# Moving the places of attention, layer-norm, mixing and gating steps between the half items of a two-layer trunk

**Trace summary.** The page is one execution under the profiler, slowest core; times in us unless marked ns, Lnnn a source line. Parts: engine busy times, 40 slices in busy tenths (PEclk is TensorE's granted clock), DMA queues, the critical chain, the costliest instruction groups (busy, mean ns, idle before and its releaser), DMA issues.

```text
span 258.0 us, 4462 instructions
## 1 busy us (share of the span) xinstructions
PE 250.2 (97%) x1658; PEld 224.5 (87%) x1658; DVE 197.6 (77%) x411; ACT 158.2 (61%) x301; POOL 25.5 (10%) x53
## 2 busy tenths in 40 slices
PE   7999999999999999999999999999999999999991
PEld 6889998899878788887888999999989999987880
DVE  2978999998997899748668708399897879872754
ACT  5868794787428863746376737458778666660231
POOL 3007140001010000010200000030003000100021
PEclk9999999999999999999999999999999999999999
DMA  7999979450444566545547960816254341010004
GB/s 232 391 395 335 316 248 330 159 165 0 163 165 156 187 239 234 174 151 166 167 158 243 336 237 3 290 43 207 113 168 163 115 155 58 31 53 0 4 1 163
DMA packets 22453, 44.59 MB, mean 173 GB/s; under 512 B 1056, under 2 KB 1568, under 8 KB 22432
## 3 DMA queue, kind: packets, MB, share of 16 engines
q1 hardware_dynamic: 21424, 42.60, 48.4%
q10 hardware_dynamic: 864, 1.19, 1.3%
q0 software_dynamic: 144, 0.52, 0.5%
HBM read 43.26 MB, written 1.05 MB: 172 GB/s over the span
## 4 chain that ended last, share of the span: by engine, by line
PE 85%; DVE 6%; issue 2%; POOL 1%; DMA 1%; ACT 1%; POOLq 0%; DVEq 0%; ACTq 0%
PE products L1095 12%; PE products L1099 12%; PE products L1097 12%; PE products L1136 11%; PE products L1137 11%; PE products L1139 11%; PE turned L1025 3%; PE products L1117 3%; PE attended L1180 3%; DVE w_lo L816 2%; PE products L1128 1%; DMA hn<-in_x_turned 1%; PE scores L1157 1%; PE scores L1159 1%; PE scores L1158 1%
## 5 line engine op out<-in xcount | busy, mean ns | idle before, releaser
L816 DVE TENSOR_TENSOR w_lo<-w_raw,w_hi 128x1024 fp32r<-128x1024 f32 x74 | 88.9, 1225 | 6.9 <-ACT w_hi L668 6.1
L668 ACT CAST w_hi<-w_raw 128x1024 fp32r<-128x1024 f32 x74 | 75.6, 1047 | 24.5 <-PE products L1099 9.2
L1095 PE MATMUL products<-hnT_hi,w_hi 128*128 128x256 f32 x288 | 82.4, 286 | 0.0
L1099 PE MATMUL products<-hnT_hi,w_lo 128*128 128x256 f32 x288 | 81.5, 283 | 0.0
L1097 PE MATMUL products<-hnT_lo,w_hi 128*128 128x256 f32 x288 | 81.5, 283 | 0.0
L1095 PEld LDWEIGHTS products<-hnT_hi,w_hi 128*128 128x128 f32 x288 | 55.2, 192 | 0.6 <-DVE w_lo L816 0.4
L1097 PEld LDWEIGHTS products<-hnT_lo,w_hi 128*128 128x128 f32 x288 | 55.2, 192 | 0.0
L1099 PEld LDWEIGHTS products<-hnT_hi,w_lo 128*128 128x128 f32 x288 | 55.2, 192 | 0.0
L724 ACT ACTIVATE probs<-probs,least 128x128 f32<-128x128 f32 (+1 forms) x48 | 21.4, 447 | 23.2 <-DVE least L965 23.2
L1136 PE MATMUL products<-w_hi,hnT_hi 128*128 128x512 f32 x80 | 31.9, 399 | 0.1
L1137 PE MATMUL products<-w_hi,hnT_lo 128*128 128x512 f32 x80 | 31.2, 390 | 0.0
(11 more groups left out here) (176 smaller groups left out, 348.3 us busy)
## 6 DMA issues: line engine op xcount, KB each, us to landing
w_raw<-in_c_w_in SPq DMA_DIRECT2D x16, 1024.0 KB, 5.4
w_raw<-in_ab_w_in SPq DMA_DIRECT2D x12, 1024.0 KB, 5.3
w_raw<-in_ab_w_out SPq DMA_DIRECT2D x4, 1024.0 KB, 5.0
w_raw<-in_c_w_out SPq DMA_DIRECT2D x4, 1024.0 KB, 5.1
w_raw<-in_ab_w_in SPq DMA_DIRECT2D x4, 256.0 KB, 4.4
w_raw<-in_ab_w_in SPq DMA_DIRECT2D x2, 512.0 KB, 7.5
h<-in_x SPq DMA_DIRECT2D x2, 512.0 KB, 11.2
out<-hn SPq DMA_DIRECT2D x2, 320.0 KB, 2.6
```

Source lines behind the costliest of these rows:

```text
L668: nc.scalar.copy(w_hi[:, n % SPLIT_SLOTS, :, :], w_raw[:, half % RAW_SLOTS, part, :]).then_inc(hi_ready, 1)
L816: nc.vector.tensor_tensor(w_lo[:, n % SPLIT_SLOTS, :, :], w_raw[:, half % RAW_SLOTS, part, :], w_hi[:, n % SPLIT_SLOTS, :, :].bitcast(fp32 ...
L1095: nc.tensor.matmul(to, wh, hi[:, chunk, :], start=begins and c % 2 == 0, stop=False, skip_group_check=True)
L1099: last = nc.tensor.matmul(to, wl, hi[:, chunk, :], start=False, stop=ends, skip_group_check=True)
```

**Old kernel.**

| | before |
|---|---|
| median of 3 runs | 260.38 us |
| the profiled execution's own time | 259.79 us |
| its span in the trace | 258.0 us |
| TensorE matmul busy | 250.2 us (97%) |
| VectorE busy | 197.6 us (77%) |
| ScalarE busy | 158.2 us (61%) |
| granted TensorE clock | 0.998 of full speed |

**Computes.**

```python
# even layer
u, v, g_a, q, k, vv, g_b = jnp.split(hn @ w_in, cuts, axis=-1)
v = layer_norm(gelu(v), ln_g, ln_b)
mixed = einsum('gts,bnsgc->bntgc', tril(w_s), v in chunks of 128) + b_s   # 4 groups
y_a = gelu(u) * mixed * silu(g_a)
y_b = causal softmax attention(q, k, vv, 8 heads of 64) * silu(g_b)       # 256 positions: one block
h = h + concatenate([y_a, y_b]) @ w_out
# odd layer: 16 heads of 64, three dilated windows merged by their softmax denominators
h = h + (dilated_mixture(q, k, v) * silu(g)) @ w_out
```

**Change tried.** Only numbers in the tables of places change, by one to eight half items; no instruction is added or taken away. (`LAST_ROUND` is only wrapped differently.) In the even set of heads, the scores of head 7 go from place 19 to 18, those of head 5 from 11 to 12, the division of head 2 from 6 to 8 and that of head 7 from 21 to 19. The second layer norm goes from 17 to 18, the first mixing from 21 to 20, the second from 21 to 23, the multiplication of the first mixed tile with u from 28 to 32, that of the second from 33 to 25, and the last turning from 46 to 47. In the odd sets a few scores, divisions, transposes and values move by one or two.

```diff
 HEADS_AT = (
     ((18, 24),
      (6, 8, 10, 13, 18, 19, 21, 23),
-     (5, 5, 6, 11, 13, 13, 18, 21),
-     (4, 4, 5, 10, 10, 11, 12, 19)),
-    ((14, 21),
+     (5, 5, 8, 11, 13, 13, 18, 19),
+     (4, 4, 5, 10, 10, 12, 12, 18)),
+    ((14, 20),
      (6, 9, 11, 13, 14, 15, 17, 19),
-     (4, 7, 7, 8, 13, 14, 15, 15),
-     (3, 4, 5, 6, 11, 13, 13, 14)),
-    ((15, 26),
-     (6, 7, 9, 12, 15, 17, 21, 24),
-     (5, 5, 7, 9, 12, 12, 15, 21),
-     (3, 4, 6, 6, 10, 10, 12, 18)),
+     (4, 7, 7, 7, 13, 14, 15, 15),
+     (3, 3, 5, 6, 11, 13, 13, 14)),
+    ((14, 26),
+     (6, 9, 10, 12, 14, 17, 21, 24),
+     (5, 5, 7, 9, 12, 12, 13, 21),
+     (3, 4, 4, 6, 10, 10, 12, 19)),
 )
 EVEN_AT = (
-    (6, ("gelu_inner", 3)), (8, ("gelu_outer", 3)), (11, ("layer_norm", 0)), (17, ("layer_norm", 1)),
-    (21, ("mix", 0)), (21, ("mix", 1)), (23, ("gelu_inner", 5)), (25, ("gating", 0)), (24, ("gelu_outer", 5)),
-    (26, ("y_pair", 0)), (28, ("mix_u", 0)), (27, ("y_pair", 1)), (33, ("mix_u", 1)), (38, ("gating", 1)),
-    (45, ("y_pair", 2)), (46, ("y_pair", 3)),
+    (6, ("gelu_inner", 3)), (8, ("gelu_outer", 3)), (11, ("layer_norm", 0)), (18, ("layer_norm", 1)),
+    (20, ("mix", 0)), (23, ("mix", 1)), (23, ("gelu_inner", 5)), (24, ("gating", 0)), (24, ("gelu_outer", 5)),
+    (25, ("y_pair", 0)), (32, ("mix_u", 0)), (27, ("y_pair", 1)), (25, ("mix_u", 1)), (41, ("gating", 1)),
+    (45, ("y_pair", 2)), (47, ("y_pair", 3)),
 )
```

More of the change, by code:

```diff
@@ L43 @@
 SOON, AHEAD, RATE, MOST_TURNS, LAG = 4, 13, 2.0, 5.0, 2
-LAST_ROUND = {2: 6, 3: 7, 4: 13, 5: 10, 6: 6, 7: 9, 8: 9, 9: 12, 10: 11, 11: 17, 12: 19, 13: 19, 14: 20, 15: 16, 16: 20, 17: 22,
-              18: 24, 19: 23, 20: 25, 21: 21, 22: 28, 23: 29}
+LAST_ROUND = {2: 6, 3: 7, 4: 13, 5: 10, 6: 6, 7: 9, 8: 9, 9: 12, 10: 11, 11: 17, 12: 19, 13: 19, 14: 20,
+              15: 16, 16: 20, 17: 22, 18: 24, 19: 23, 20: 25, 21: 21, 22: 28, 23: 29}
 LAGS = {4: 0, 5: 2, 6: 4, 7: 0, 8: 2, 9: 5, 10: 7, 11: 1, 12: 4, 13: 10, 14: 4, 15: 1}
```

**Estimate beforehand.** The prediction took TensorE to bound the kernel, busy for 250.2 of 258.0 us. From 260.38 us it took 0.8 us of waits and added 0.1 us for a switch: 259.7 us, between 259.2 and 260.5 us.

**Effect.** Run time stayed within half a per cent, down by 0.47%.

The changed kernel took 259.01 us (median of 6 runs, 258.84 to 259.26) beside 260.24 us before (6 runs, 259.95 to 260.43): a ratio of 0.9953, with a 95% interval of 0.9942 to 0.9964, that is 0.9 to 1.5 us faster. A second comparison, further down, gave a ratio of 0.9968 (0.9956 to 0.9980), 0.5 to 1.1 us. The two intervals overlap near 1.0 us.

What follows compares the result with a forecast made beforehand.

Steps and rivals of the forecast that it cites:

- TensorE bounds the kernel, and only its waits can be won: Whole kernel: TensorE is busy 250.2 of 258.0 us; reordering other engines' steps can give back only its moments of standing still.
- The order of VectorE's steps makes the wait at the mixing: Even layer, ahead of the mixing: division and last head's mask stand behind the second layer norm, costing TensorE 0.8 us.
- The sum: Whole kernel: 260.38 us, less 0.8 us of waits, plus 0.1 us for a switch, gives 259.7 us.
- 0.8 us of waits: Even layer: TensorE loses 0.28 us ahead of the transposes and 0.51 us ahead of the mixing; both should vanish.
- one more switch: Even layer's mixing: splitting it costs one more switch between kinds of matmuls, about 0.1 us.
- The term put at nothing: Odd sets' moves touch waits of 0.2 us at most, counted as nothing; multiplications with u and gating have room.
- The range, 259.2 to 260.5 us: Whole kernel's time, around 259.7 us; faster by over 0.2%: 0.55, within 0.2%: 0.32, slower by over 0.2%: 0.13.
- The way to the other side: the last turned pair: Last turned pair, 0.69 us later: a weight's low part ahead on VectorE makes TensorE stand still 1.26 us, giving 261.0 us.

Runs made afterwards that it cites:

- second comparison: The whole change run once more against the kernel before, on the same chip and beside the same runs as the five moves: 259.23 us beside 260.06 us, ratio 0.9968.
- three traces that hold the even layer's moves: Against the kernel before: the whole change (259.01 us), its even-layer moves alone with odd sets at their old places (259.23 us), the whole change once more (259.23 us).

**Why the prediction named the right wait and too small a gain.**

- **TensorE bounds the kernel, and only its waits can be won.** Right: it stays busy for 249.1 of 257.1 us, the work is unchanged, and the gain that the traces show is waits.
- **The order of VectorE's steps makes the wait at the mixing.** Right, and it is the main cause. Before, the mask of the last head and a division stood behind the second layer norm, and TensorE lost 0.28 us ahead of the transposes and 0.51 us ahead of the mixing. With the layer norm put behind the last head's scores, and nothing else changed, both waits were gone. The stretch around the mixing is shorter by 0.77, 0.79 and 0.79 us in three traces that hold the even layer's moves. The Trainium skill (PSUM — Partial Sum Buffer, "Engine vs sequencer instructions") has the queues of ScalarE, VectorE and GpSimd as strictly first in, first out; by that rule a mask behind a layer norm waits for all of it, and the trace agrees, with the mask ending at 77.25 us before and 74.50 us after.
- **The sum: 260.38 us less 0.8 us of waits, plus 0.1 us for one more switch, and nothing for all other moves.** This is the step that failed, by its size: inside the traces the change is worth 0.88 to 0.96 us and not 0.7 us.
  - The waits were a little larger. With only the layer norm and the last head's scores moved, the product behind the mixing came 0.87 us earlier: besides the two waits of 0.79 us, the first mixing matmul behind its wait took 0.18 us to the next one, where 0.11 us is the pace, and the first transpose 0.17 us.
  - The switch was sized rightly. With the mixing cut in two and no wait left, the stretch gave 0.77 to 0.79 us, about 0.1 us less than these 0.87 us. It paid: with the mixing left whole and VectorE's other steps moved, its second half waited 0.23 us for the layer norm, and the stretch gave 0.55 us.
  - The term put at nothing was the largest miss. The scores of head 5, which the prediction does not name, waited for a mask on VectorE too; moving them brought 0.13 us in each of the three traces. The odd layer brought 0.06 us, and the end of the even layer, where the last turning moved, cost 0.06 us. With only these scores and the division of head 2 moved, nothing was won (260.32 us beside 260.24 us): 0.14 us was won, and the mixing took 0.41 us more, of which 0.27 us came with that division. The move counts only once TensorE no longer waits for VectorE at the mixing.
- **The range, 259.2 to 260.5 us.** Too high at its lower end, but the traced gain alone would not have left it: 260.38 - 0.9 is 259.5 us. The kernel before took 260.24 us in six runs and not the 260.38 us from which the sum starts, and the first comparison gave 1.23 us, 0.3 us more than the traces hold. The second comparison gave 0.83 us, and there the changed kernel took 259.23 us, inside the range. That the first median fell below the range is therefore in part chance. Two things that differ between executions were seen: in the first pair of traces the first products came 0.12 us earlier, in the second 0.33 us later, though nothing was changed there; and in one execution with the scores of head 5 at their old place they cost 0.27 us more than in the trace of before. How much of the 0.3 us these are is open.
- **The way to the other side: the last turned pair.** It moved later, and no weight's low part got ahead of it; its low part ended 0.58 us ahead of the product that needs it, where it had been 0.65 us before.
- **Only cutting and moving the mixing would have been slower.** The prediction didn't ask what each half is worth. With these two places changed alone the first mixing waited 2.5 us for the mask, and the kernel took 263.61 us, 3.4 us more than before; in its traced execution 1.72 us arose at the mixing and 2.2 us in the first 11 us. VectorE's order brings the gain; the mixing's new places pay only beside it.

**What to carry to other kernels.**

Where one engine is 97% busy and every engine goes through a fixed list, look for the few places at which the bound engine waits, and read on the releasing engine what stood between the needed step and its input: a long step that nobody waits for yet goes behind a short one that the bound engine needs next. Time won ahead of such a wait is worth nothing until the wait itself is gone, and a step moved on the releasing engine can make the wait longer, as it did here by 0.27 us behind the moved division of head 2. Follow the start of the same product through both traces: that tells a gain of 0.1 us from the start's spread, which the total time does not.

**What the runs showed of the hardware that was not expected.**

The start can cost more than this change is worth. TensorE is kept busy with matmuls of 128 columns from 1.05 us on. The products that follow, from some 5.7 us on, ran at full pace in the trace of before (pairs 0.46 us apart); with only the two halves of the mixing moved, far behind the start, they ran at half pace until 10.3 us (pairs 0.85 us apart), which cost 2.2 us. The clock's record at full speed, 2.4 GHz, begins at 4.66 us in the first of these traces and at 10.49 us in the second. The Trainium skill (TensorE: Matmul & The Clock Gate, "What's actually happening") says that the count of slow matmuls at a kernel's start varies from run to run; the traces agree as far as they go, as full speed begins at 4.02 and 5.62 us in the two of the changed kernel. All four times of the slow case lie between 263.45 and 263.73 us, so the three without a trace probably started the same way; why was not tried.
